# A two-layer hybrid decoder step on one core: two operands in one weight tile, other sources for three sums, and the mixer's steps in other slots

### Which function is being tuned?

```python
h = x + 0.5 * swiglu_ffn(rms_norm(x, ffn1_norm), ffn1_w_gate_up, ffn1_w_down)       # 1024 -> 2816 -> 1024
u = rms_norm(h, mix_norm)
aq, ak, av, dn_raw, dn_z, dn_b, dn_a, gate_a, gate_d = split_in(u @ w_in)
q, k = rope(rms_norm(aq, q_norm), pos), rope(rms_norm(ak, k_norm), pos)
o_a = swa_prompt(q, k, v, sinks)      # 8 heads, 2 key heads, band of 128; the samples against their cache
qkv, new_conv = short_conv(dn_raw, conv_buf, conv_w)                 # 4 taps, then SiLU
dq, dk = l2_norm(dq) * 128 ** -0.5, l2_norm(dk)                      # 4 heads of 128
beta = sigmoid(dn_b);  g = -exp(A_log) * softplus(dn_a + dt_bias)
o_d = gated delta rule of (dq, dk, dv, g, beta)                      # chunks of 128 here, I + A inverted for each chunk
o_d = rms_norm(o_d, dn_out_norm) * silu(dn_z)
h = h + (sigmoid(gate_a) * (o_a @ w_attn_o) + sigmoid(gate_d) * (o_d @ w_dn_o)) @ w_out
y = h + 0.5 * swiglu_ffn(rms_norm(h, ffn2_norm), ffn2_w_gate_up, ffn2_w_down)
```

### What was edited?

The unit of beta and alpha gets head and rest side by side in one weight tile (columns 0 to 7 and 8 to 15 of 72), so that two matmuls for each tile of the operand do what three did, and the two parts are added after the turn. The sums of squares of the delta queries no longer come from matmuls with a column of ones, with all squares made on ScalarE: the queries are turned on TensorE, squared on ScalarE and summed on VectorE. The output norm's sums go from ScalarE's accumulation in eight instructions to two squares and two reductions on VectorE. The left side of the first chunk's decay is made on ScalarE instead of VectorE, the decay product goes by heads, and the mask of the decay comes behind A. Many steps change slots: the turn of the keys from 13 to 15, prompt attention, the samples' last steps and the turn of the attention outputs one slot sooner, and on ScalarE the delta steps of a slot stand ahead of those of attention. The spread of the second norm's factor moves from the middle of tile 1 to the end of tile 0.

```diff
+        BA_COLS = 72
+
+        def ba_cols(t, r, lo, hi):
+            return slot(t, r, 0, KT).rearrange("p (k m) -> p k m", k=KT)[:, :, lo:hi]
+
         def split_head(L, u, r, use):
 
             nc.scalar.wait_ge(w_loaded[r], L * (16 * UNITS // RING) + (use * 16 + 16))
             nc.scalar.wait_ge(w_used.sem, w_used.at(L, u - 2))
+            if isinstance(u, int) and u % UNITS == U_BA:
+                nc.scalar.copy(ba_cols(whi, r, 0, BA_COLS), ba_cols(raw, r, 0, BA_COLS)).then_inc(w_head.sem, 1)
+                return
             n = used_tiles(u) if isinstance(u, int) else UT
             nc.scalar.copy(slot(whi, r, 0, n), slot(raw, r, 0, n)).then_inc(w_head.sem, 1)
...
         def split_whole(L, u, r):
 
+            if isinstance(u, int) and u % UNITS == U_BA:
+                nc.vector.wait_ge(w_head.sem, w_head.at(L, u + 1))
+                nc.vector.tensor_tensor(ba_cols(whi, r, 8, 16), ba_cols(raw, r, 0, 8), ba_cols(whi, r, 0, 8).bitcast(F32),
+                                        ALU.subtract).then_inc(w_tail.sem, 1)
+                return
...
                 if k == KT // 2:
                     mid()
                 for n in range(k, k + 4 if k % 4 == 0 else k):
-                    if i == 15:
-                        pe_stats(L, n)
...
@@ -770,7 +782,9 @@
             wait_unit(L, U_BA)
             for k in range(KT):
                 TE.wait_ge(xl_done.sem, xl_done.at(L, k + 1))
-                mm = product(banks[7][:, 0:N], U_BA % RING, k, tile_of(xh, k), tile_of(xl, k), k == 0, k == KT - 1)
+                both = slot(whi, U_BA % RING, k, k + 1)[:, 0:BA_COLS]
+                TE.matmul(banks[7][0:BA_COLS, 0:N], both, tile_of(xh, k), start=k == 0, stop=False)
+                mm = TE.matmul(banks[7][0:BA_COLS, 0:N], both, tile_of(xl, k), start=False, stop=k == KT - 1)
             mm.then_inc(w_used.sem, 1)
...
+            VE.tensor_copy(bt[0:FULL, 16:24], BA_[0:FULL, 2 * FULL:2 * FULL + 8]).then_inc(v_ba.sem, v_ba.mark("bt sample"))
+            VE.wait_ge(v_ba.sem, v_ba.at(L, "bt sample"))
+            b3 = bt[:, 0:16].rearrange("p (b c) -> p b c", b=2)
+            VE.tensor_tensor(b3, b3, BA_[:, 0:2 * FULL].rearrange("p (b c) -> p b c", b=2)[:, :, 8:16],
+                             ALU.add).then_inc(v_ba.sem, v_ba.mark("bt both"))
+            VE.tensor_tensor(bt[0:FULL, 16:24], bt[0:FULL, 16:24], BA_[0:FULL, 2 * FULL + 8:2 * FULL + 16],
+                             ALU.add).then_inc(v_ba.sem, v_ba.mark("bt2"))
...
-            if grp == "q":
-                SE.activation(sq4, cv[:, cv_off(grp):cv_off(grp) + 4 * N], ACT.Square).then_inc(a_conv.sem, a_conv.mark("sq", grp))
...
-        def pe_stats(L, n):
-
-            c, h = n // 4, n % 4
-            s3 = sq4.rearrange("p (h t) -> p h t", h=4)
-            if n == 0:
-                TE.wait_ge(a_conv.sem, a_conv.at(L, "sq", "q"))
-                TE.wait_ge(v_at.sem, v_at.at(L, "kT"))
-            TE.matmul(B7[:, 440 + n:441 + n], s3[:, h, tok(c)], one_col, start=True, stop=True)
-            if n == 7:
-                pe_stats_sample(L, "q")
...
             TE.wait_ge(a_conv.sem, a_conv.at(L, "sq sample", grp))
+            if grp == "q":
+                TE.wait_ge(v_at.sem, v_at.at(L, "kT"))
             TE.matmul(B7[0:FULL, o:o + 1], osq[:, :], one_col, start=True,
...
-        def act_k_stats(L):
-            for c in range(2):
-                SE.wait_ge(pe_dn.sem, pe_dn.at(L, "k tok", c))
-                for h in range(H):
-                    SE.activation(hs(M[0][("T", "U")[c]], h), hs(CB[c][0], h), ACT.Square,
-                                  accum_out=kss[:, 4 * c + h:4 * c + h + 1]).then_inc(a_dn.sem, a_dn.mark("kss", c, h))
...
+        def act_q_squares(L, c):
+            SE.wait_ge(pe_dn.sem, pe_dn.at(L, "q tok", c))
+            SE.activation(q_squares(c), CB[1][c][:, :], ACT.Square).then_inc(a_dn.sem, a_dn.mark("q squares", c))
+
+        def dve_q_squares(L, c):
+            VE.wait_ge(a_dn.sem, a_dn.at(L, "q squares", c))
+            VE.tensor_reduce(qss[:, 4 * c:4 * c + 4], hd4(q_squares(c)), AX.X, ALU.add).then_inc(v_dn.sem, v_dn.mark("q sum", c))
+
+        def pe_q_turn(L, c):
+            if c:
+                TE.wait_ge(v_dn.sem, v_dn.at(L, "A", 1, 3))
+            else:
+                TE.wait_ge(a_dn.sem, a_dn.at(L, "K", 1))
+            pe_turn(L, c, lambda h: cvt("q", h)[:, tok(c)], CB[1][c], "q tok", (v_conv, ("silu", 1)))
...
         def dve_stats(L, grp):
             o = {"k": 0, "q": 40}[grp]
-            VE.wait_ge(pe_dn.sem, pe_dn.at(L, "stats", grp))
             if grp == "k":
                 VE.wait_ge(a_dn.sem, a_dn.at(L, "kss", 1, 3))
-            VE.tensor_scalar(st[:, o:o + 8], kss[:, :] if grp == "k" else B7[:, 440:448], 1.0, 4 * EPS, ALU.mult,
+            else:
+                VE.wait_ge(v_dn.sem, v_dn.at(L, "q sum", 1))
+            VE.tensor_scalar(st[:, o:o + 8], {"k": kss, "q": qss}[grp][:, :], 1.0, 4 * EPS, ALU.mult,
                              ALU.add).then_inc(v_dn.sem, v_dn.mark("ss", grp))
...
-        def dve_decay_lhs(L, c):
...
         def act_decay_lhs(L, c):
-            SE.wait_ge(a_conv.sem, a_conv.at(L, "stage", LAST_IN_CRAW))
-            SE.wait_ge(g_mix.sem, g_mix.at(L, "conv", LAST_IN_CRAW))
-            SE.wait_ge(v_conv.sem, v_conv.at(L, "tap3", 4 * LAST_IN_CRAW + 3))
+            if c:
+                SE.wait_ge(a_conv.sem, a_conv.at(L, "stage", LAST_IN_CRAW))
+                SE.wait_ge(g_mix.sem, g_mix.at(L, "conv", LAST_IN_CRAW))
+                SE.wait_ge(v_conv.sem, v_conv.at(L, "tap3", 4 * LAST_IN_CRAW + 3))
             SE.wait_ge(v_ba.sem, v_ba.at(L, "g"))
...
         def pe_decay(L, c):
...
-            TE.matmul(CB[c][1][:, :], con[:, K_GT:K_GT + P], M[c]["B"][:, :], start=True,
-                      stop=True).then_inc(pe_dn.sem, pe_dn.mark("D", c))
+            TE.wait_ge(a_dn.sem, a_dn.at(L, "tg", c, 3))
+            for h in range(H):
+                mm = TE.matmul(hs(CB[c][1], h), con[:, K_GT:K_GT + P], hs(M[c]["B"], h), start=True, stop=True)
+            mm.then_inc(pe_dn.sem, pe_dn.mark("D", c))
...
         def dve_decay(L, c):
-            VE.wait_ge(a_dn.sem, a_dn.at(L, "E", c))
+            VE.wait_ge(v_dn.sem, v_dn.at(L, "A", c, 3))
...
         def dve_A(L, c):
             VE.wait_ge(pe_dn.sem, pe_dn.at(L, "kk", c))
-            VE.wait_ge(v_dn.sem, v_dn.at(L, "E", c))
+            VE.wait_ge(a_dn.sem, a_dn.at(L, "E", c))
...
         def act_T_in(L, c):
             SE.wait_ge(d_tout[c].sem, d_tout[c].at(L, 16))
+            if c:
+                SE.wait_ge(v_dn.sem, v_dn.at(L, "q sum", 1))
             SE.dma_start(M[c]["TU"][:, :].rearrange("p (h d) -> p h d", h=H), matrices(t_dram, c, 2)).then_inc(d_tin[c].sem, 16)
...
         def dve_qk(L, c):
             VE.wait_ge(pe_dn.sem, pe_dn.at(L, "qk", c))
+            VE.wait_ge(v_dn.sem, v_dn.at(L, "E", c))
...
         def act_onorm(L, c):
 
             SE.wait_ge(v_dn.sem, v_dn.at(L, "o", c))
-            for h in range(H):
-                SE.activation(hs(M[0][("T", "Y")[c]], h), hs(M[c]["B"], h), ACT.Square,
-                              accum_out=oss[:, 4 * c + h:4 * c + h + 1]).then_inc(a_dn.sem, a_dn.mark("oss", c, h))
+            SE.activation(M[0]["T"] if c == 0 else hd4(M[0]["Y"][:, :]), hd4(M[c]["B"][:, :]),
+                          ACT.Square).then_inc(a_dn.sem, a_dn.mark("osq", c))
+
+        def dve_onorm_sum(L, c):
+            VE.wait_ge(a_dn.sem, a_dn.at(L, "osq", c))
+            VE.tensor_reduce(oss[:, 4 * c:4 * c + 4], M[0]["T"] if c == 0 else hd4(M[0]["Y"][:, :]), AX.X,
+                             ALU.add).then_inc(v_dn.sem, v_dn.mark("oss", c))
 
         def dve_onorm(L):
-            VE.wait_ge(a_dn.sem, a_dn.at(L, "oss", 1, 3))
+            VE.wait_ge(v_dn.sem, v_dn.at(L, "oss", 1))
...
         def pe_slot(L, s):
             if s == 4:
                 pe_ba_turn(L)
-            if s == 13:
+            if s == 14:
                 pe_decay(L, 0)
+            if s == 15:
                 pe_k_turn(L, 0)
                 pe_k_turn(L, 1)
-            if s == 16:
                 pe_stats_sample(L, "k")
-            if s == 19:
+            if s == 20:
                 pe_decays(L)
                 pe_kk(L, 0)
+            if s == 30:
+                pe_stats_sample(L, "q")
+            if s == 33:
+                pe_q_turn(L, 0)
+                pe_q_turn(L, 1)
...
-            if s == 51:
+            if s == 50:
                 pe_s_pv(L)
             for p in range(4):
-                if s == 56 + 5 * p:
+                if s == 55 + 5 * p:
                     pe_pv(L, 2 * p + 1)
-                if s == 55 + 5 * p:
+                if s == 54 + 5 * p:
                     pe_pv(L, 2 * p)
                     pe_probs(L, 2 * p + 1)
-                if s == 54 + 5 * p:
+                if s == 53 + 5 * p:
                     pe_probs(L, 2 * p)
-                if s == 52 + 5 * p:
+                if s == 51 + 5 * p:
```

(135 more changed lines are left out.)

### What did one profiled run look like?

How to read it: one execution, slowest core, us unless ns; L and a number is a source line. 1 busy time by engine, 2 the same in 40 slices (tenths; PEclk the granted TensorE clock), 3 DMA queues, 4 the chain that set the end, 5 groups by cost and what they waited for, 6 DMA issues and landing times.

```text
span 1263.2 us, 25531 instructions
## 1 busy us (share of the span) xinstructions
PE 1234.0 (98%) x10118; PEld 1219.9 (97%) x10118; DVE 896.8 (71%) x1587; ACT 584.6 (46%) x839; POOL 109.7 (9%) x201
## 2 busy tenths in 40 slices
PE   6999999999999999999999999999999999999999
PEld 6999999889999999999999999999899999999999
DVE  6777655868659877775567776568775798777755
ACT  5444443633446444443444444445444465444443
POOL 1000001066000000000000001001740000000000
PEclk9999999989999999999999999999999999999999
DMA  7455756444334555545545556555333345545555
GB/s 273 169 199 172 259 200 236 175 145 148 134 109 146 196 187 184 188 171 202 194 166 200 173 193 209 199 196 176 123 132 134 109 171 197 197 170 191 175 200 167
DMA packets 38883, 226.20 MB, mean 179 GB/s; under 512 B 4761, under 2 KB 10209, under 8 KB 13569
## 3 DMA queue, kind: packets, MB, share of 16 engines
q1 hardware_dynamic: 29088, 205.19, 46.6%
q10 hardware_dynamic: 8896, 16.37, 3.7%
q0 software_dynamic: 832, 3.72, 0.9%
HBM read 216.69 MB, written 10.85 MB: 180 GB/s over the span
## 4 chain that ended last, share of the span: by engine, by line
PE 81%; DVE 7%; ACT 5%; DMA 3%; POOL 3%; issue 2%; ACTq 0%; DVEq 0%; SPq 0%
PE bank L332 25%; PE bank L333 24%; PE bank L334 24%; DVE wlo L313 2%; ACT whi L308 2%; POOL dinv L1126 1%; POOL dtmp L1122 1%; DVE cv L870 1%; DMA a_dram<-m1B 1%; PE bank L1047 1%; PE bank L1153 1%; DMA dblk<-a_dram 1%; DMA a_dram<-m0B 1%; DMA x<-xT 1%; PE bank L1733 0%
## 5 line engine op out<-in xcount | busy, mean ns | idle before, releaser
L332 PE MATMUL bank<-xh,whi 128*128 128x264 f32 x2032 | 592.7, 292 | 11.8 <-DVE xl L2584 9.0
L333 PE MATMUL bank<-xl,whi 128*128 128x264 f32 x2032 | 578.0, 284 | 0.0
L334 PE MATMUL bank<-xh,wlo 128*128 128x264 f32 x2032 | 577.6, 284 | 0.0
L313 DVE TENSOR_TENSOR wlo<-raw,whi 128x2048 fp32r<-128x2048 f32 (+2 forms) x248 | 437.2, 1768 | 34.3 <-ACT whi L308 33.0
L332 PEld LDWEIGHTS bank<-xh,whi 128*128 128x128 f32 x2032 | 385.1, 190 | 14.4 <-DVE wlo L2577 8.9
L333 PEld LDWEIGHTS bank<-xl,whi 128*128 128x128 f32 x2032 | 385.2, 190 | 0.4
L334 PEld LDWEIGHTS bank<-xh,wlo 128*128 128x128 f32 x2032 | 383.2, 189 | 0.0
L308 ACT CAST whi<-raw 128x2048 fp32r<-128x2048 f32 (+1 forms) x191 | 354.9, 1859 | 26.6 <-PE bank L334 21.5
L332 PE MATMUL bank<-hh,whi 128*128 128x264 f32 x704 | 200.4, 285 | 0.0
L334 PE MATMUL bank<-hh,wlo 128*128 128x264 f32 x704 | 199.8, 284 | 0.0
L333 PE MATMUL bank<-hl,whi 128*128 128x264 f32 x704 | 199.3, 283 | 0.0
(11 more groups left out here) (388 smaller groups left out, 1355.3 us busy)
## 6 DMA issues: line engine op xcount, KB each, us to landing
raw<-stream SPq DMA_DIRECT2D x193, 1024.0 KB, 4.8
states<-states ACTq DMA_DIRECT2D x4, 1024.0 KB, 5.0
out_dns<-states ACTq DMA_DIRECT2D x8, 512.0 KB, 3.0
raw<-stream SPq DMA_DIRECT2D x2, 512.0 KB, 6.6
t_dram<-pair POOLq DMA_DIRECT2D x2, 512.0 KB, 6.0
kc<-kct ACTq DMA_DIRECT2D x2, 512.0 KB, 6.2
vc<-vct ACTq DMA_DIRECT2D x2, 512.0 KB, 8.2
m0TU<-t_dram ACTq DMA_DIRECT2D x2, 512.0 KB, 3.7
```

The source lines that it names most:

```text
L313: return nc.vector.tensor_tensor(slot(wlo, r, lo, hi), slot(raw, r, lo, hi), slot(whi, r, lo, hi).bitcast(F32), ALU.subtract)
L332: nc.tensor.matmul(out, wh, mh, start=start, stop=False)
L333: nc.tensor.matmul(out, wh, ml, start=False, stop=False)
L334: return nc.tensor.matmul(out, wl, mh, start=False, stop=stop)
```

### How long did it take before?

| | |
|---|---|
| device time, median of 3 runs | 1263.11 us (1262.42 to 1264.95) |
| time of the profiled execution | 1265.03 us |
| its span in the profile | 1263.2 us |
| PE (TensorE matmuls) busy | 1234.0 us, 98% |
| DVE (VectorE) busy | 896.8 us, 71% |
| ACT (ScalarE) busy | 584.6 us, 46% |
| POOL (GpSimd) busy | 109.7 us, 9% |
| chain that ended last | PE 81%, DVE 7%, ACT 5%, DMA 3%, POOL 3% |

### What did the forecast say?

TensorE, busy for 98% of the span, was taken to bound the mixer. Dropped matmuls (4.5 us) and ended waits (9.7 us) gave 14.2 us at most, less about 3.5 us given back: 1252.4 us, range 1248.0 to 1258.0.

### Faster or slower?

New time over old: 1.0174, so slower.

The changed kernel takes 1285.14 us in the median of four runs (1279.03 to 1287.90) against 1262.76 us for the kernel before: a ratio of 1.0174 with a 95% interval of 1.0153 to 1.0196, slower by 22 us. The profiled execution took 1282.79 us, its span is 1281.0 us.

The account below looks back on a forecast made before the run.

Parts of the forecast that it names:

- 3.5 us for all that the moved steps would cost: Given back from the gain: less cover for the norm's chain, attention's wait points moving, the inverted blocks' return; about 3.5 us.
- The sum: On TensorE, 4.5 us of dropped matmuls plus 9.7 us of ended waits: 14.2 us of gain at most.
- the slower case: Moved steps make waits as long as those removed: some 17 us of new waits give 1266 us; slower 0.04.
- The first product: Product for beta and alpha on TensorE: one matmul of three dropped per operand tile, 16 x 284 ns = 4.5 us.
- the four waits that were to go: TensorE's waits for query squares 3.2 us, SiLU 3.0, m0K 2.4 and at tile 0's end 1.1; together 9.7 us.
- The fourth: TensorE's wait of 1.1 us, which the spread moved to the end of tile 0 should end.
- no slack: Return of the inverted blocks, which TensorE meets with 0.2 us to wait in each layer; part of the 3.5 us.

### Why was the prediction wrong?

It forecast 1252.4 us, a gain of 10.7 us, and the kernel took 1285.1 us.

**The main cause.** The change makes TensorE wait 2.25 us in each layer for the second chunk's output, and after that wait its granted clock is at 0.50 (1.2 of 2.4 GHz) for about 20 us. The wait comes from the order of two steps in one slot of VectorE's table: attention, one slot sooner, brings 2.85 us of scores in front of the output step. This is shown both ways. With only these two steps in the other order the changed kernel took 1264.3 us, and the clock stayed at 1.00 there; with 2.5 us of idle reductions in front of the output step and nothing else of the change, the kernel before took 1285.2 us instead of 1262.4. All four runs of the changed kernel had a mean clock of 0.976 to 0.984, all ten with the two steps in the other order 0.989 to 1.000. The two waits are 4.5 us long; most of the rest of the 21 us is half clock: in the profiled executions the clock lost 24.3 us with the scores first (0.019 x 1281.0) and 8.8 us with the output first (0.007 x 1262.2). On the gate itself the page "TensorE: Matmul & The Clock Gate" of the Trainium skill (Part 1) says that the array's clock is halved when the engine has been idle and released by sustained work. The trace agrees in the two levels, 0.50 and 1.00; but the clock stayed at 0.50 for about 20 us in which TensorE counted as busy throughout.

**The step that failed: 3.5 us for all that the moved steps would cost, and nothing for the clock.** The sum took 14.2 us of gain and gave back 3.5 us. The prediction named the attention steps among those that might bring new waits, and gave 1266 us for the case that some 17 us of them came, each priced at its own length; it put the chance of slower at 4%. The new and grown waits (4.5 us for the output, 4.0 for the sample states, 3.5 for the keys' squares, 2.0 and 1.9 for two smaller ones, and 1.4 us more for `craw`, a finished tile that VectorE takes out of TensorE's bank) add up to 17.3 us: five times what the sum gave back, and as large as the slower case assumed. But sum and slower case both left out the clock, whose loss grew by 18.0 us where the two spans differ by 17.8 us (which by subtraction leaves 17.5 us for the waits and the work that went). The trace of the kernel before shows that the clock can answer a wait, in a stretch that the prediction did not look at, around the wait of 1.6 us for the query squares:

```profile
265.00:270.00 5.00, 3.38 (x21) 3.20 (x20) 3.68 (x7) 3.20 (x7) 4.29 (x10) 0.79 0.44 184
270.00:275.00 5.00, 5.00 (x27) 5.00 (x26) 0.24 (x1) 0.00 (x0) 3.90 (x15) 0.53 0.01 3
```

These are stretches of 5 us of the kernel before, with TensorE's busy time second and the granted clock third from the end.

**The order inside a slot was not read.** "One slot sooner" was taken as a shift of all steps of attention against the rest. What it does depends on which steps meet in a slot and which of them is listed first; that stood in the table.

**The first product was mis-sized.** The prediction took 284 ns for each of 16 matmuls dropped, 4.5 us. That is the duration of one matmul, and in a dense row they start 0.12 us apart, since they overlap. The product for beta and alpha, from its first matmul to the next step, took 2.91 us before (208.12 to 211.03) and takes 2.11 us now (207.24 to 209.35): 0.8 us in each layer, 1.6 us in all. The page "TensorE: Matmul & The Clock Gate" of the Trainium skill (Back-to-back issue gap) gives N / 2.4 GHz + 2.5 ns as the isolated gap between two matmuls at full clock, by which an estimate for 264 columns is 112 ns; the 0.12 us of the trace are near it.

**Three of the four waits that were to go did go, but others took their place.** The waits for the query squares, SiLU and m0K (the result of the delta step u0, copied by ScalarE), 8.6 us together, are gone as forecast. The fourth, 1.1 us for `craw`, which the earlier spread of the norm's factor was to end, grew to 2.5 us; no run took that apart. New are those for the keys' squares (3.5 us: ScalarE first stands at the transfer of A, which VectorE makes one slot later now), for attention's steps, and of 2.0 us in the levels of the inverse. When two orders in VectorE's table are mended (the output step ahead of the scores, and the update of the sample states ahead of the attention denominators, which ends the wait of 4.0 us) the kernel takes 1260.1 us, 0.23% below the kernel before, and no more. Taking out the wait for the keys' squares as well did not help: the time was 1262.9 us, and in one layer TensorE waited 3.2 us for the inverted blocks instead. The prediction had said of this return that it has no slack, and that holds.

**What the rest of the change is worth at full clock.** The times of single runs follow their mean clock. The kernel before took 1259.5 us in a run at 1.000 and 1264.2 at 0.996; with the output step ahead of the scores it was 1257.2 at 1.000 and 1268.4 at 0.989; with the states ahead too, 1256.1 at 1.000. So 3.4 us of the forecast 10.7 are there when no dip spoils them, by one run of each. Span times mean clock, an estimate of the span at full clock, says much the same from all runs (medians, good to about 1 us): 1257.0 us before, 1256.4 for the change, 1253.6 with the output step ahead, 1253.2 with the states ahead too, and 1252.4 with the keys' squares ahead as well. By it the last order gains at most a little at full clock, and loses it again to dips. Which of the small waits brings a dip was not settled: the wait of 1.0 us for attention's sample step (L1623) left the clock at 1.00 in the changed kernel and was followed by half clock in layer 0 of the kernel with both orders mended.

### What carries over to other kernels?

Where TensorE is busy all the time, price a new wait not by its length alone: look in the trace for a wait of like length in the same stage and read the granted clock behind it; here 2.2 us cost 11 in the mean of two layers. One execution is not enough for that, since a dip behind a short wait can come in one and not in the next. When steps move between slots, list for each engine which steps now share a slot and in which order, and put first the one that TensorE needs next. Take the cost of one matmul in a dense row from the distance between starts, not from its mean duration.

### What did the runs show of the hardware?

In the changed kernel the clock, once down, stayed at 0.50 for about 20 us in each layer although TensorE counted as busy for 5.00 of each 5.00 us; in that time it did full products with pairs of two-column matmuls (most of the first 16 products of the sample states) between them, and the clock rose behind the last of these and the turn of the outputs. That end is not fixed: with the idle reductions in the kernel before, the half clock lasted about 14 us in layer 0 and ended while such pairs were still going on, and about 24 us in layer 1. Not every wait is followed by a fall: in the changed kernel 1.6 us at `craw` (230 to 235) and 1.7 us at the keys' squares (250 to 255) left it at 1.00. With the output step ahead of the scores, 1.8 and 1.7 us at the same two places were followed by 0.78 (230 to 235) and 0.67 (255 to 260). The mean clock of the same kernel differs from run to run: with both orders mended and the keys' squares ahead, eleven runs went from 1254.7 us at a mean clock of 0.999 to 1270.9 us at 0.987.
